# Signing and summing two to four of the sixteen index heads on VectorE and GpSimd

## The diff under test

In tiles 1 to 5 the heads 1, 5, 9 and 13, in tiles 6 and 7 the heads 1 and 9, have no diagonal matmul any more. VectorE multiplies relu by the signed weight (wtok in place of absw) for them, and GpSimd copies the first into acc and adds the others to it, in fp32. The last step of a chunk, which was a ScalarE copy from PSUM to acc, is a VectorE add of PSUM to acc. In tile 3 the table ON_DVE has place 5 instead of 4.

```diff
--- before.py
+++ after.py
@@ -844,7 +844,8 @@
             dve('tt', (B_c, B_sw), (B_dg,), out=Dg, in0=ident.unsqueeze(1).broadcast_to([128, 16, 128]),
                 in1=sgnw[:, k, :].unsqueeze(2).broadcast_to([128, 16, 128]), op=ALU.mult)
 
-        ON_DVE = {1: (1, 3, 5, 7), 2: (1, 3, 5, 7), 3: (1, 4, 7), 4: (1, 5), 5: (1, 5), 6: (1,), 7: (1,)}
+        ON_POOL = {k: (1, 5, 9, 13) if k < 6 else (1, 9) for k in range(1, 8)}
+        ON_DVE = {1: (1, 3, 5, 7), 2: (1, 3, 5, 7), 3: (1, 5, 7), 4: (1, 5), 5: (1, 5), 6: (1,), 7: (1,)}
 
         def stage_X(k):
 
@@ -859,14 +860,16 @@
 
             def fin(i):
                 c0, wc, p = items[i]
+                o = acc[:, c0:c0 + wc]
                 for a in range(2):
                     h = 2 * p + a
                     rt = Rt[(2 * i + a) % 4]
-                    pe_op(lambda e, h=h, rt=rt: e.matmul(psb[G[4]][:, 0:wc], Dg[:, h, :], rt[:, 0:wc],
-                                                              start=(h == 0), stop=(h == 15)),
-                          (B_dg, B_rt[(2 * i + a) % 4]), (PS[G[4]],), 0.4233e-3 * wc + 0.02)
+                    if h not in ON_POOL[k]:
+                        pe_op(lambda e, h=h, rt=rt: e.matmul(psb[G[4]][:, 0:wc], Dg[:, h, :], rt[:, 0:wc],
+                                                             start=(h == 0), stop=(h == 15)),
+                              (B_dg, B_rt[(2 * i + a) % 4]), (PS[G[4]],), 0.4233e-3 * wc + 0.02)
                 if p == 7:
-                    act(acc[:, c0:c0 + wc], psb[G[4]][:, 0:wc], AF.Copy, (PS[G[4]],), (Ba,))
+                    dve('tt', (PS[G[4]], Ba), (Ba,), out=o, in0=psb[G[4]][:, 0:wc], in1=o, op=ALU.add)
 
             def item(i):
                 if i < len(items):
@@ -888,8 +891,17 @@
                             act(Rt[ri][:, 0:wc], psb[pi][:, 0:wc], AF.Relu, (PS[pi], B_sw), (B_rt[ri],),
                                 scale=absw[:, k, h:h + 1])
                         else:
-                            dve('ts', (PS[pi], B_sw), (B_rt[ri],), out=Rt[ri][:, 0:wc], in0=psb[pi][:, 0:wc],
-                                scalar1=0.0, scalar2=absw[:, k, h:h + 1], op0=ALU.max, op1=ALU.mult)
+                            w_ = wtok if h in ON_POOL[k] else absw
+                            dve('ts', (PS[pi], B_sw, B_wt), (B_rt[ri],), out=Rt[ri][:, 0:wc], in0=psb[pi][:, 0:wc],
+                                scalar1=0.0, scalar2=w_[:, k, h:h + 1], op0=ALU.max, op1=ALU.mult)
+                            if h in ON_POOL[k]:
+                                o, rt = acc[:, c0:c0 + wc], Rt[ri]
+                                if h == 1:
+                                    P.op('pool', lambda e, o=o, rt=rt: e.tensor_copy(out=o, in_=rt[:, 0:wc]),
+                                         (B_rt[ri],), (Ba,), cost=1.0)
+                                else:
+                                    P.op('pool', lambda e, o=o, rt=rt: e.tensor_tensor(out=o, in0=rt[:, 0:wc], in1=o, op=ALU.add),
+                                         (B_rt[ri], Ba), (Ba,), cost=1.0)
                 elif i >= 2:
                     fin(i - 2)
             for i in range(len(items) + 2):
```

## The program it belongs to

```python
head_scores = jax.nn.relu(jnp.einsum('bqhd,bsd->bqhs', qib, k_idx_f))
score = jnp.einsum('bqhs,bqh->bqs', head_scores, wib) * idx_scale          # (B,QB,S)
...
score = jnp.where(causal[None], score, -jnp.inf)
_, sel = lax.top_k(score, n_sel)                                           # (B,QB,K)
```

## Where the time went without the edit

| | before |
|---|---|
| time, median of 3 | 2242.68 us (2241.87 to 2255.36) |
| profiled execution, time | 2226.24 us |
| profiled execution, span of its slowest core | 2224.7 us (all cores 2205.5 to 2224.7) |
| TensorE busy | 2118.2 us, 95% |
| VectorE busy | 756.8 us, 34% |
| ScalarE busy | 587.4 us, 26% |
| GpSimd busy | 233.1 us, 10% |
| granted clock, all cores | 0.984 to 0.990 |

### Its profile

One profiled execution on the slowest core, in us unless ns is written; L12 is line 12 of the kernel. 1 busy time (PEld: TensorE's weight loads), 2 busy tenths in 40 slices (PEclk: granted clock), 3 DMA queues, 4 the chain that ended last, 5 costly groups with the idle time before them and its releaser, 6 DMA issues.

```text
span 2224.7 us, 36399 instructions; the slowest of 8 cores (2205.5 to 2224.7 us)
## 1 busy us (share of the span) xinstructions
PE 2118.2 (95%) x13626; PEld 1232.6 (55%) x13626; DVE 756.8 (34%) x1432; ACT 587.4 (26%) x1012; POOL 233.1 (10%) x272
## 2 busy tenths in 40 slices
PE   4899999999999999979998799999999999999998
PEld 3754443357344558534467654444588744444887
DVE  2334218878587772232442330000011111000111
ACT  3456325674665634400000230000000000000000
POOL 1010010000000000110110011111111111111110
PEclk9999999999999999999999999999999999999999
DMA  9894453315344466539894456555455756554674
GB/s 211 202 166 73 76 76 53 53 34 77 71 79 94 96 133 130 76 71 138 183 201 91 58 72 78 76 77 76 64 69 73 96 77 78 77 76 65 103 123 110
DMA packets 310092, 213.25 MB, mean 96 GB/s; under 512 B 16928, under 2 KB 285472, under 8 KB 307616
## 3 DMA queue, kind: packets, MB, share of 16 engines
q0 software_dynamic: 272832, 137.15, 49.2%
q1 hardware_dynamic: 37088, 73.77, 10.3%
HBM read 323.90 MB, written 25.69 MB: 157 GB/s over the span
## 4 chain that ended last, share of the span: by engine, by line
PE 87%; DMA 5%; DVE 4%; ACT 2%; issue 2%; POOL 0%; DVEq 0%; ACTq 0%; POOLq 0%; SPq 0%
PE ps L309 62%; PE ps L1448 14%; PE ps L865 3%; DMA arena<-w_out 3%; PE ps L877 3%; ACT arena L264 2%; DVE arena L284 2%; PE ps L984 2%; PE ps L1019 1%; DVE arena L285 1%; DMA arena<-w_in 1%; PE ps L476 1%; DMA arena<-w_pa 1%; DVE arena L283 1%; PE ps L497 0%
## 5 line engine op out<-in xcount | busy, mean ns | idle before, releaser
L309 PE MATMUL ps<-arena 128*128 128x512 bf16 (+2 forms) x8384 | 1575.4, 346 | 51.8 <-DMA arena<-w_out 14.4
L309 PEld LDWEIGHTS ps<-arena 128*128 128x128 bf16 x8384 | 805.1, 98 | 749.3 <-issue 80.6
L264 ACT ACTIVATE arena<-ps 128x512 f32<-128x512 f32 (+4 forms) x450 | 260.8, 581 | 1166.5 <-PE ps L309 1040.1
L1448 PE MATMUL ps<-arena 128*128 128x256 bf16 x2816 | 307.7, 273 | 2.6 <-DVE arena L283 2.6
L1448 PEld LDWEIGHTS ps<-arena 128*128 128x128 bf16 x2816 | 275.4, 98 | 35.4 <-issue 3.5
L283 DVE TENSOR_TENSOR arena<-ps,arena 128x512 bf16<-128x512 f32 (+2 forms) x128 | 84.2, 658 | 585.4 <-PE ps L309 541.8
L264 ACT ACTIVATE arena<-ps,arena 128x512 bf16<-128x512 f32 (+1 forms) x388 | 227.9, 659 | 68.3 <-PE ps L865 56.5
L303 POOL DMA_DIRECT2D arena<-w_in x98 | 85.8, 885 | 865.8 <-PE ps L309 482.6
L284 DVE TENSOR_SCALAR_CACHE_REDUCE arena<-arena 128x512 bf16<-128x512 f32 (+6 forms) x112 | 172.5, 1540 | 6.1 <-DVE arena L285 1.0
L283 DVE TENSOR_TENSOR arena<-arena 128x128 bf16<-128x128 bf16 (+10 forms) x304 | 132.2, 462 | 108.7 <-ACT arena L264 76.6
L264 ACT ACTIVATE arena<-arena 128x2048 bf16<-128x2048 f32 (+4 forms) x135 | 97.4, 721 | 220.0 <-PE ps L309 182.3
(11 more groups left out here) (40 smaller groups left out, 455.7 us busy)
## 6 DMA issues: line engine op xcount, KB each, us to landing
arena<-w_in POOLq DMA_DIRECT2D x96, 512.0 KB, 7.5
arena<-w_gate POOLq DMA_DIRECT2D x44, 512.0 KB, 7.7
arena<-w_up POOLq DMA_DIRECT2D x44, 512.0 KB, 7.6
arena<-x_perm SPq DMA_DIRECT2D x16, 1024.0 KB, 9.2
arena<-w_down POOLq DMA_DIRECT2D x32, 512.0 KB, 7.6
gscr<-arena SPq DMA_DIRECT2D x48, 256.0 KB, 2.4
arena<-gscr SPq DMA_DIRECT2D x48, 256.0 KB, 8.6
arena<-x_perm SPq DMA_DIRECT2D x32, 256.0 KB, 12.6
```

Source lines behind the costliest of these rows:

```text
L264: return P.op('act', lambda e: e.activation(out=out, in_=in_, func=func, **kw), reads, writes, cost=0.2 + 0.9e-3 * n)
L309: ins = e.matmul(out, pairs[i][0], pairs[i][1], start=(i == 0), stop=(i == n - 1))
L1448: ins = e.matmul(psb[tt][:, 0:256], aT[:, f0 + c, tt * 128:(tt + 1) * 128], slot[:, c, 0:256], start=(f0 + c == 0), stop=(f0 + c == 21))
```

## Forecast, written ahead of the run

TensorE was taken to bound the index and attention stages. 12 us of dropped matmuls, less 2 to 3 us perhaps lost at existing waits, with the added adds fitting in free time, gave about 10 us net: 2233 us, range 2216 to 2256.

## Measured

New time over old: 1.0111, so slower.

The changed kernel takes 2267.32 us (2265.22 to 2270.34, 4 runs) where the kernel before took 2242.27 us beside it: ratio 1.0111, interval 1.0092 to 1.0131, some 25 us slower. The profiled execution took 2265.22 us, the span of its slowest core (core 6) 2263.6 us. The experiments ran on chips on which the kernel before took 2226 and 2227 us, as its profiled execution did, so ratios are compared, not times. In the profiled execution of the changed kernel cores 4 to 7 had a lower granted clock (0.966 to 0.970) than cores 0 to 3 (0.975 to 0.980), so what follows is read on core 1, and a repeat on another chip, with 0.976 to 0.982 on all cores, is among the experiments.

What follows compares the result with a forecast made beforehand.

Steps and rivals of the forecast that it cites:

- 12 us of TensorE work goes, and nearly all of it comes off the end: Index and attention stages: 50 x 0.218 + 10 x 0.11 = 12 us of dropped diagonal matmuls saved, 2 to 3 us perhaps lost.
- 13 us of adds go to an engine with a quarter of its time free: Chunk ends: 19 VectorE adds of 0.69 us replace 19 ScalarE copies, some 13 us; the order fills what they delay.
- The way named for a slower outcome: GpSimd add behind DMA issues stalls VectorE, then TensorE: 2 us at each of 19 chunks, 2268 us; slower by over 1%: 0.16.
- the room of 2.8 us per add: GpSimd in the densest stretch, 29 diagonal matmuls in 20 us: three times VectorE's 0.69 us fits, not beside two DMA issues.

## Looking back

### Why the prediction was wrong

The forecast was 10 us faster, as a change within 1%; measured were 25 us slower. "Stages" below are the index and attention stages of core 1, from the first q.k matmul to the last transpose of a bisection's mask: 514.1 us in the kernel before, 540.2 us in the changed one. "List matmuls" are the projection matmuls that the planner puts into TensorE's gaps.

- **"12 us of TensorE work goes, and nearly all of it comes off the end" is the step that failed first.** The removal was counted rightly, and TensorE was over 99% busy from 500 to 779 us. But with the 60 diagonal matmuls dropped and nothing added the kernel took 2223.69 us against 2225.94, and the stages shrank by 2 us. The order puts list matmuls wherever it expects TensorE to wait, so TensorE looks full whoever sets the pace; and the list had ended within 0.9 us of the last bisection's mask. Work taken from TensorE makes that list end sooner, and then TensorE waits for VectorE: 5.3 us with the removal alone. A full engine is a bound only if what fills it is not movable.
- **"13 us of adds go to an engine with a quarter of its time free", with the order filling what they delay, failed as well, and it is the larger error.** The sum priced them at nothing. With only the 19 copies from PSUM moved from ScalarE to VectorE, and no matmul dropped, the kernel before became 0.65% slower and its stages 11.2 us longer, against 12.3 us of copies. In the index stage of tile 5 VectorE's idle time is mainly the 0.54 us that each relu waits for TensorE, in a fixed rhythm of relu, bisection pass, relu, every 3.87 us; the run shows that little of it was room for more.
- **What was not in the sum at all: one dependency record for the whole score row.** The final add of a chunk and GpSimd's first copy for the next chunk touch different columns, but both are recorded on the same buffer, so the add has to follow that copy, and the copy follows the next chunk's first VectorE relu. With the waits tracked by chunk and every instruction kept, the ratio of the changed kernel to the kernel before fell from 1.0094 to 1.0046, and its stages from 539.7 to 527.2 us.
- **Nor was the load of 768 KB that VectorE needs behind the last mask but one.** SyncE's fixed queue has it behind stores of results of list matmuls. On core 1 VectorE stood idle there 11.7 to 12.4 us in the changed kernel, until the load landed, and 5.65 us in the kernel before, where ScalarE ended the wait; with 164 list matmuls held back for the last bisection it was 5.07 us, and the stages fell to 533.6 us.
- **The way named for a slower outcome, 26 us of net loss from an add stuck behind GpSimd's DMA issues, had about the right size by luck: its mechanism was wrong.** Adds did get behind DMA issues (one started at 647.90 us, 2 us after its relu, behind two of them), but with all of GpSimd's copies and adds running and the final copy on ScalarE the kernel took 0.9989 of the time before. A GpSimd add of 512 columns took 1.16 us, within the room of 2.8 us per add that was worked out, and VectorE waited for GpSimd 0.5 us in all. The prediction's bound on that engine held.
- **The main cause, then, is the final sum on VectorE and the order that came with it; the stages follow VectorE and not TensorE.** The final sum on VectorE in place of ScalarE is 16 us of the loss (stages 511 to 527 us): 12 us up to the last mask but one, as much as the copies or adds themselves take, and 4 us of longer idle time for the load behind it. The whole-row waits are 12.5 us (527 to 540 us), 10 and 2 us in the same split. The dropped matmuls and GpSimd's work together give 3 us back. At the end of a chunk of 512 columns in tile 5 two relus on VectorE came 6.67 us apart in place of 3.87. TensorE's 100 list matmuls that were spent in the meantime are missing at the end, where it idles 22.4 us for the last mask; that wait is a sign of the loss and not its cause, since holding list matmuls back removed it and left 20 of the 26 us.

Three limits of this account. The step from order to time was shown by changing waits and engines, each with its order planned anew; a run with the changed kernel's work in the old order was not made. The late load is read from traces and from the run with the list held back; a run that moved only the load was not made. And the list was held back in one way only.

The Trainium skill, "Perfetto Trace Analysis", section "Optimizing Scalar/DVE Operations", warns that GpSimd and VectorE share an SBUF read port, so that moving work between them might not help. The traces here show next to nothing of it: with GpSimd's adds the relus on VectorE took 748 ns, as before, and the bisection passes over 2048 columns 2341 ns against 2342. One small VectorE operation on SBUF operands took 0.83 us in place of 0.22 and ended with the GpSimd add that ran beside it (core 1 of the changed kernel):

```profile
647.90 1.18 POOL L903 TENSOR_TENSOR arena<-arena 128x512 f32<-128x512 bf16 x1
648.27 0.83 DVE L285 SCALAR_TENSOR_TENSOR arena<-arena 128x1 f32<-128x1 f32 x1
```

It was the only one of some 110 such operations in these stages that took more than 0.3 us; in the kernel before none did.

### What to carry to other kernels

Where a planner fills an engine with movable work, don't read the bound from that engine's busy share: find how much of the filler is left at the last place that needs it, and which engine the stage waits for there. Idle time of an engine inside a tight round of hand-offs need not be room; price an operation put into it in full until a run says otherwise. When a new writer joins a buffer, look at the grain at which its dependencies are recorded: here a writer waited for one of other columns, and that cost nearly as much as the added work. And look at what stands in a DMA queue ahead of a load that the critical engine needs: more filler put more stores ahead of it.

### What the runs showed of the hardware

GpSimd's add of 512 columns (fp32 plus bf16) took 1.161 us and its cast from bf16 to fp32 0.61 us, where VectorE's add from PSUM took 0.690 us. Its add of 256 columns, from the groups by shape in core 1 of the changed kernel, 324 to 858 us:

```profile
L903 POOL TENSOR_TENSOR arena<-arena 128x256 f32<-128x256 bf16 x7 | 4.7, 674 | 26.0 <-DVE arena L284 26.0
```

With 674 ns for 256 columns that is 1.9 ns per added column. The Trainium skill, "GPSIMD Engine Reference", section "Elementwise — side-by-side cycle accounting", gives 4497 ns for an fp32 add of 2048 columns; a quarter of it, 1124 ns as an estimate for 512 columns, is near the 1161 ns measured.

While TensorE waited for the last mask (0.23 us busy of 22) the granted clock fell, and behind the wait it was 0.50, the lower of its two levels (1.2 GHz), as the windows of core 1 of the changed kernel show; there the transposes took up to 314 ns in place of 219:

```profile
836.00:858.00 22.00, 0.23 (x2) 0.00 (x0) 18.24 (x40) 0.60 (x1) 1.75 (x2) 0.57 0.54 73
858.00:862.00 4.00, 2.02 (x18) 1.81 (x19) 0.51 (x1) 1.51 (x3) 0.00 (x0) 0.50 0.00 0
```
